# Norm weights applied as rows in one VectorE product, and 24 normed blocks transposed by DMA through a ring of six buffers instead of on TensorE

**Profile.** How to read it: one execution, slowest core, us unless ns; L and a number is a source line. 1 busy time by engine, 2 the same in 40 slices (tenths; PEclk the granted TensorE clock), 3 DMA queues, 4 the chain that set the end, 5 groups by cost and what they waited for, 6 DMA issues and landing times.

```text
span 699.6 us, 11587 instructions; the slowest of 8 cores (696.1 to 699.6 us)
## 1 busy us (share of the span) xinstructions
PE 675.2 (97%) x3704; PEld 322.3 (46%) x3704; DVE 446.3 (64%) x595; ACT 323.7 (46%) x631; POOL 190.1 (27%) x286
## 2 busy tenths in 40 slices
PE   2999899999999999999999999999999999999996
PEld 1454445444455445444444444444444444444442
DVE  4496857866656988888886132247777777733233
ACT  4364646454377666656655120125545545422112
POOL 3278302305101453543433000003434242320000
PEclk9999999999999999999999999999999999999999
DMA  8998636042986988864346033225444533002421
GB/s 189 199 212 226 186 135 214 0 162 90 172 271 183 154 148 140 151 107 89 60 68 121 6 135 121 101 110 106 76 78 73 86 65 61 1 3 88 145 99 61
DMA packets 23064, 82.08 MB, mean 117 GB/s; under 512 B 2955, under 2 KB 3467, under 8 KB 22749
## 3 DMA queue, kind: packets, MB, share of 16 engines
q0 software_dynamic: 9504, 35.26, 30.2%
q1 hardware_dynamic: 13357, 45.81, 19.4%
q10 hardware_dynamic: 144, 0.26, 0.1%
HBM read 98.19 MB, written 18.40 MB: 167 GB/s over the span
## 4 chain that ended last, share of the span: by engine, by line
PE 89%; DMA 9%; ACT 1%; POOL 0%; issue 0%; SPq 0%; DVE 0%; DVEq 0%; ACTq 0%; POOLq 0%
PE PS L322 53%; PE PS L404 30%; DMA slots<-w_str 5%; DMA regX<-xp 4%; PE PS L453 2%; PE PS L335 2%; PE PS L486 1%; POOL slots L1103 0%; PE PS L380 0%; SPq L1286 0%; ACT hbuf L556 0%; ACT hbuf L769 0%; ACT slots L780 0%; DVE slots L1048 0%; DVE regY L859 0%
## 5 line engine op out<-in xcount | busy, mean ns | idle before, releaser
L322 PE MATMUL PS<-h2T,slots 128*128 128x512 bf16 x1408 | 307.9, 379 | 0.0
L322 PEld LDWEIGHTS PS<-h2T,slots 128*128 128x128 bf16 x1408 | 136.2, 98 | 160.5
L715 ACT ACTIVATE regZ<-PS,cst_sb 128x1024 f32<-128x1024 f32 x88 | 106.0, 1204 | 124.0 <-PE PS L322 123.7
L993 DVE SCALAR_TENSOR_TENSOR regZ<-PS,cst_sb,regZ 128x1024 f32<-128x1024 f32 x88 | 112.9, 1283 | 51.0 <-ACT regZ L726 19.4
L404 PE MATMUL PS<-regY,regX 128*128 128x512 bf16 x660 | 144.6, 379 | 0.0
L1240 POOL TENSOR_TENSOR regX<-regZ 128x1024 bf16<-128x1024 f32 x44 | 87.7, 1993 | 190.2 <-ACT regZ L731 190.2
L322 PE MATMUL PS<-regY,slots 128*128 128x512 bf16 x512 | 116.8, 384 | 1.5 <-DVE regY L838 1.5
L998 DVE SCALAR_TENSOR_TENSOR regZ<-PS,cst_sb,regZ 128x1024 f32<-128x1024 f32 x88 | 113.0, 1284 | 6.7 <-DVE regZ L993 0.4
L404 PEld LDWEIGHTS PS<-regY,regX 128*128 128x128 bf16 x660 | 64.6, 98 | 79.5
L322 PEld LDWEIGHTS PS<-regY,slots 128*128 128x128 bf16 x512 | 49.5, 99 | 58.0 <-issue 4.5
L556 ACT ACTIVATE hbuf<-slots 128x1024 bf16<-128x1024 f32 x15 | 15.9, 1057 | 118.6 <-DVE slots L1032 118.6
(11 more groups left out here) (121 smaller groups left out, 486.3 us busy)
## 6 DMA issues: line engine op xcount, KB each, us to landing
slots<-w_str POOLq DMA_DIRECT2D x52, 512.0 KB, 6.4
regX<-xp SPq DMA_DIRECT2D x32, 512.0 KB, 5.0
x1d<-regX SPq DMA_DIRECT2D x16, 512.0 KB, 2.9
slots<-x1d SPq DMA_DIRECT2D x16, 512.0 KB, 3.3
yp<-slots SPq DMA_DIRECT2D x15, 512.0 KB, 2.8
regY<-w_down POOLq DMA_DIRECT2D x11, 512.0 KB, 7.1
regX<-w_out POOLq DMA_DIRECT2D x2, 1024.0 KB, 20.5
stf_sb<-st_ffn SPq DMA_DIRECT2D x1, 704.0 KB, 6.0
```

The costliest lines, as they stand in the source:

```text
L322: ins = e.matmul(out, lhsT=w[:, k, half * 128:(half + 1) * 128], rhs=rhsT[:, k, cols], start=k == 0, stop=k == 7)
L715: e.activation(out=t[:, h, 2:1026], in_=unit(where("up", H, j, h)), func=AF.Identity, scale=cc(C_FW + 3 * c), bias=cc(C_FB + c)).then_inc( ...
L993: e.scalar_tensor_tensor(out=t[:, h, 1:1025], in0=unit(u), scalar=cc(C_FW + 3 * c + 1), in1=t[:, h, 1:1025], op0=ALU.mult, op1=ALU.add).th ...
```

**Starting point.**

| what | value |
|---|---|
| median of 3 runs | 701.72 us (700.24 to 702.81) |
| profiled execution, its own time | 701.29 us |
| span of the slowest core in it | 699.6 us (cores: 696.1 to 699.6) |
| TensorE matmul busy | 675.2 us (97%), 3704 instructions |
| VectorE busy | 446.3 us (64%) |
| ScalarE busy | 323.7 us (46%) |
| GpSimd busy | 190.1 us (27%) |
| granted TensorE clock, slowest core | 0.996 |
| stages on the slowest core | output projections 2 and 3 from 183.5 us; up projection from 213.8 us |

**Computes.**

```python
def _rmsnorm(x, g):
    y = x * lax.rsqrt(jnp.mean(x * x, axis=-1, keepdims=True) + EPS)
    return y * g

h = _rmsnorm(x, norm_mix)
proj = h @ w_in                                  # 1024 -> 2048: u, gb, gc, v
a = pooled_means_minus_token(u) @ w_pool * pool_scale
b = gb * causal_conv3(gc * v)
x = x + concat([a, b]) @ w_out                   # 1024 -> 1024
h = _rmsnorm(x, norm_ffn)
up = h @ w_up                                    # 1024 -> 5632
val, gate = split(causal_conv3(up) + bias)
x = x + (silu(gate) * val) @ w_down              # 2816 -> 1024
y = _rmsnorm(x, norm_final)
```

**Modification.** The weights of both norms come in as 128 equal rows (`gmix`, `gffn`, 512 KB each). For x2, x3 and all 16 h blocks, VectorE makes inverse times weights times block in one scalar_tensor_tensor (`weigh`); ScalarE's scaled copy of h is gone. These 24 blocks are transposed by SyncE's `dma_start_transpose`, straight from a ring of six bf16 buffers to `hT` or `h2T`: no TensorE transposes, no PSUM bank, no VectorE product behind. x0, x1 and the decode rows stay on TensorE. The block computations of x2 move to pairs 4 to 7 of the input projection of t = 1. Two of the six buffers, and a third, lie in `regZ`, which the up projection also uses, so its step j = 2 waits for the last six transposes. On SyncE's queue the transposes stand between spills and loads.

```diff
-XTURN = ({2: 0, 4: 1, 5: 2, 6: 3},) + 2 * ({2: 0, 3: 1, 5: 2, 6: 3},)
-XSTAT = ({1: 0, 3: 1, 4: 2, 5: 3},) + 2 * ({1: 0, 2: 1, 4: 2, 5: 3},)
+XTURN = {2: 0, 4: 1, 5: 2, 6: 3}
+XSTAT = ({1: 0, 3: 1, 4: 2, 5: 3}, {4: 0, 5: 1, 6: 2, 7: 3}, {2: 0, 3: 1, 4: 2, 6: 3})
...
-        HB = [regZ[:, 5132:5644].bitcast(BF16), regZ[:, 5644:6156].bitcast(BF16), hbuf[3][:]]
+        HB = [hbuf[i][:] for i in range(3)] + [regZ[:, 5132:5644].bitcast(BF16), regZ[:, 5644:6156].bitcast(BF16), hbuf[3][:]]
...
+        FLIGHT = [f"{k}_{i}" for k in ("x2", "h0", "x3", "h1", "h2", "h3") for i in range(4)]
+        FLOWN = {n: q for q, n in enumerate(FLIGHT)}
...
@@ TensorE, in_proj @@
-                    if t >= 2 and p < 2:
-                        turn(f"h{t - 2}_{p + 2}", 6 + p)
-                    if t < 3 and p in XTURN[t]:
-                        i = XTURN[t][p]
-                        turn(ahead(t, i), 6 if t == 0 else 6 + i % 2)
+                    if t == 0 and p in XTURN:
+                        turn(ahead(t, XTURN[p]), 6)
@@ TensorE, out_proj @@
-                    if i >= 2:
-                        turn(f"h{t}_{i - 2}", 6 + i % 2)
-                    elif t == 3:
-                        turn(f"h2_{i + 2}", 6 + i % 2)
@@ TensorE, up_proj @@
-                                    e.wait_ge(*turned(f"h{t}_{q}"))
+                                    e.wait_ge(*flown(f"h{t}_{q}"))
...
-                    if H == 0 and j < 2:
-                        turn(f"h3_{j + 2}", 6)
@@ ScalarE, stats @@
+                elif name in FLOWN:
+                    q = FLOWN[name]
+                    if q >= 6:
+                        e.wait_ge(*flown(FLIGHT[q - 6]))
+                    else:
+                        e.wait_ge(*turned_ps("x1_3"))
@@ ScalarE, norm_h @@
-                e.wait_ge(*inverted(name))
-                e.activation(out=normed(name), in_=source(name), func=AF.Copy,
-                             scale=rs_all[:, NO[name]:NO[name] + 1]).then_inc(*h_scaled.now(name))
@@ ScalarE, tap0 @@
                     elif q == 2:
-                        e.wait_ge(*turned_ps("h3_3"))
+                        e.wait_ge(*h_scaled("h3_3"))
+                        for name in FLIGHT[-6:]:
+                            e.wait_ge(*flown(name))
@@ VectorE @@
+            def weigh(name):
+
+                n = NO[name]
+                invert(name)
+                e.wait_ge(*inverted(name))
+                if name == "h0_0":
+                    e.wait_ge(*l_gffn())
+                elif name == "x2_0":
+                    e.wait_ge(*l_gmix())
+                e.scalar_tensor_tensor(out=normed(name), in0=source(name), scalar=rs_all[:, n:n + 1],
+                                       in1=gffn_sb if name[0] == "h" else gmix_sb, op0=ALU.mult,
+                                       op1=ALU.mult).then_inc(*(h_scaled if name[0] == "h" else scaled).now(name))
@@ VectorE, out_proj @@
                 for i in range(4):
                     add_out(t, i)
-                    if i >= 2:
-                        turn(f"h{t}_{i - 2}")
-                    elif t == 3:
-                        turn(f"h2_{i + 2}")
-                    invert(f"h{t}_{i}")
+                    if t == 3 and i == 0:
+                        weigh("h2_3")
+                    elif i > 0:
+                        weigh(f"h{t}_{i - 1}")
...
+                if t != 2:
+                    weigh(f"h{t}_3")
@@ SyncE @@
+            def turn(t, i):
+
+                n = 4 * t + i
+                name = f"h{t}_{i}"
+                if n == 0:
+                    e.wait_ge(*d_new_s(0))
+                e.wait_ge(*h_scaled(name))
+                e.dma_start_transpose(out=h2T[:, :, n * 128:(n + 1) * 128],
+                                      in_=normed(name)).then_inc(*l_turn[FLOWN[name] % 6].now(name))
+
+            def turn_x(t, i):
+
+                name = f"x{t}_{i}"
+                if i == 0:
+                    e.wait_ge(*in_mm(t - 2, "gb", 3))
+                e.wait_ge(*scaled(name))
+                e.dma_start_transpose(out=hT[t % 2][:, :, i * 128:(i + 1) * 128],
+                                      in_=normed(name)).then_inc(*l_turn[FLOWN[name] % 6].now(name))
...
-            for i in range(4):
+            for i in range(3):
                 load_xn(f"x2_{i}")
             for i in range(4):
                 load_xr(0, i)
-            for i in range(3):
-                load_xn(f"x3_{i}")
+            e.wait_ge(*d_new_s(0))
+            e.wait_ge(*stc_new(3))
+            e.wait_ge(*b_new_s(3))
+            e.wait_ge(*cvsave_m(3))
+            e.dma_start(out=gmix_sb, in_=gmix[:, :]).then_inc(*l_gmix.now())
+            load_xn("x2_3")
+            for i in range(4):
+                turn_x(2, i)
+                if i < 3:
+                    load_xn(f"x3_{i}")
+            e.dma_start(out=gffn_sb, in_=gffn[:, :]).then_inc(*l_gffn.now())
             e.dma_start(out=stf_sb[:].rearrange("p a b c -> p (a b c)"), in_=st_ffn[:, :]).then_inc(*l_stf.now())
             for t in range(4):
                 for i in range(4):
                     spill(t, i)
+                    if i > 0:
+                        turn(t, i - 1)
                     if t < 3 and i > 0:
                         load_xr(t + 1, i - 1)
+                turn(t, 3)
                 if t < 3:
                     load_xr(t + 1, 3)
                 if t == 0:
                     store_small_states()
                     load_xn("x3_3")
+                    for i in range(4):
+                        turn_x(3, i)
```

More of the change, by code:

```diff
@@ L84, in build_nc @@
     gfin = din("gfin", [128, D])
+    gffn = din("gffn", [128, D])
+    gmix = din("gmix", [128, D])
     st_pool = din("st_pool", [128, 4 * NSEQ * 15])
@@ L206, in build_nc @@
         o += 128
-        assert o <= 5132
+        assert o <= 4108
+        gffn_sb = regZ[:, 4108:5132]
+        gmix_sb = regZ[:, 1088:2112]
         PS = es.enter_context(nc.psum_tensor("PS", [128, 8, TW], F32))
@@ L221, in sub @@
             return PS[:, 7, k * NSM:(k + 1) * NSM]
-        l_cst, l_xs, l_xs2, l_stp, l_stc, l_stf, l_gfin, l_wpool, l_wout0, l_wout1, l_wdown = (
-            sig(n, 16) for n in ("l_cst", "l_xs", "l_xs2", "l_stp", "l_stc", "l_stf", "l_gfin", "l_wpool",
+        l_cst, l_xs, l_xs2, l_stp, l_stc, l_stf, l_gfin, l_gffn, l_gmix, l_wpool, l_wout0, l_wout1, l_wdown = (
+            sig(n, 16) for n in ("l_cst", "l_xs", "l_xs2", "l_stp", "l_stc", "l_stf", "l_gfin", "l_gffn", "l_gmix", "l_wpool",
                                  "l_wout0", "l_wout1", "l_wdown"))
@@ L229, in build_nc @@
         l_xr = [sig(f"l_xr{i}", 16) for i in range(4)]
+        l_turn = [sig(f"l_turn{i}", 16) for i in range(6)]
         l_xd = [sig(f"l_xd{i}", 16) for i in range(NXD)]
@@ L238, in build_nc @@
                              "down_mm", "down_sm"))
-        squared, rooted, h_scaled, um_new, us_new, usave_m, u_head, u_new, usave = (
-            sig(n) for n in ("squared", "rooted", "h_scaled", "um_new", "us_new", "usave_m", "u_head", "u_new", "usave"))
+        squared, rooted, um_new, us_new, usave_m, u_head, u_new, usave = (
+            sig(n) for n in ("squared", "rooted", "um_new", "us_new", "usave_m", "u_head", "u_new", "usave"))
         gcs_new, cvsave_m, gc_new, cv_head, cvsave, conv0, conv0_s, wp_new, folded = (
@@ L245, in build_nc @@
             sig(n) for n in ("partial", "finished_act", "f_head", "f_tap0", "f_saved", "f_silu", "x3_new", "f_tap0_s", "f_silu_s"))
-        inverted, scaled, turned, xcv_new, cv_new, conv1, conv2, conv1_s, conv2_s, b_new, b_new_s = (
-            sig(n) for n in ("inverted", "scaled", "turned", "xcv_new", "cv_new", "conv1", "conv2", "conv1_s",
+        inverted, scaled, h_scaled, turned, xcv_new, cv_new, conv1, conv2, conv1_s, conv2_s, b_new, b_new_s = (
+            sig(n) for n in ("inverted", "scaled", "h_scaled", "turned", "xcv_new", "cv_new", "conv1", "conv2", "conv1_s",
                              "conv2_s", "b_new", "b_new_s"))
@@ L296, in normed, with flown @@
             n = seq(name)
-            return {"x": hbuf[3 if n == 3 else n % 3][:], "h": HB[n % 3], "y": hbuf[n % 2][:]}[name[0]]
+            if name in FLOWN:
+                return HB[FLOWN[name] % 6]
+            return hbuf[n % 2 if name[0] == "y" else 3 if n == 3 else n % 3][:]
+        def flown(name):
+            return l_turn[FLOWN[name] % 6](name)
         def ahead(t, i):
@@ L330, in turn @@
                 placed[("turn", name)] = b
-                e.wait_ge(*(h_scaled if name[0] == "h" and name != "hs" else scaled)(name))
+                e.wait_ge(*scaled(name))
                 if ("turn", b) in emptied:
@@ L356, in in_main @@
                     for i in range(4):
-                        e.wait_ge(*turned(f"x{t}_{i}"))
+                        e.wait_ge(*(turned if t < 2 else flown)(f"x{t}_{i}"))
                 for half, (kind, j) in enumerate(PAIRS[p]):
@@ L390, in in_proj @@
                     if t == 1:
```

(25 more changed lines are left out.)

**Effect.** The kernel now needs 0.67% less time.

The changed kernel took 696.6 us (median of 8 runs), against 701.46 us for the kernel before (8 runs, shared): a ratio of 0.9933, 95% interval 0.9913 to 0.9953. That is 4.9 us faster, about half of what TensorE alone was forecast to save. One of the eight runs, at 817 us with one die at a granted clock of 0.82 to 0.86, is in the median and left out of the ratio, as are one at 822.77 us and one at 725.90 us among the runs further down.

What follows compares the result with a forecast made beforehand. The prediction took TensorE to bound the kernel in this stretch, running the output projection without a gap from 183 us. Its sum was 701.7 - 10.6 (24 blocks off TensorE) + 2 (stalls) = 693 us, range 689 to 712 us.

Steps and rivals of the forecast that it cites:

- TensorE gains 0.44 us per block, 10.6 us in all: 24 transposed blocks leave TensorE, each costing it 0.44 us and not the 0.61 us its row spans: 10.6 us saved.
- The work taken off ScalarE and VectorE is worth nothing: ScalarE's scaled copies and VectorE's products on x2 and x3 go; neither engine bounds there, so no gain by itself.
- Stalls cost 2 us: Eight transposes from about 192 us hold back the t = 3 loads and the buffer release: 2 us of stalls.
- The loads of x for t = 3 come late behind the transposes: In output projections 2 and 3, already late loads of x fall behind transposes in nearly full DMA engines; within the 2 us.
- The buffers under step j = 2 are held a little too long: At the up projection's step j = 2, about 230 us, transposes delay the buffers' release a little; within the 2 us.
- A transpose takes 3 to 5 us: Estimate for one 256 KB bf16 block, half a spill, which lands in 3.6 us; no row priced a transpose.
- x2, x3, h0 and h1 have 10 us or more of slack: Transposes of these blocks were said to have 10 us or more to spare.
- The strongest rival: Serial DMA transposes of some 8 us or more hold up the last output projection: about 717 us; slower by over 0.5%: 0.24.

**Why the prediction was right, and where it missed.**

The time forecast was 693 us with a range of 689 to 712 us and 0.66 for faster; it came out at 696.6 us, in the range and faster by 0.7%. The direction and its reason held, one term of the sum did not.

- *TensorE gains 0.44 us per block, 10.6 us in all.* Right, a little high. The eight blocks of output projections 2 and 3 took 27.6 us from start to start, 30.3 us before with six transposed blocks among them, 0.45 us each. Over the longer stretch up to the up projection, TensorE's own time, without its waits and without what a lower clock cost, fell from 191.0 to 182.0 us, 0.41 us for each of 22 blocks. With 24 sets of transposes without use put back on TensorE it was 191.2 us again, and the kernel took 707.74 us (701.19 us for the kernel before on the same chip). This is the main cause of the measured gain: 24 transposed blocks off the engine that bounds the kernel.
- *The work taken off ScalarE and VectorE is worth nothing.* No gain from it was seen: with TensorE's transposes back, and that work still gone, the kernel was no faster than the one before but 6.6 us slower (about 5 us of it a wait that the experiment itself made, and the lower clock behind it).
- *Stalls cost 2 us.* This is the term that was mis-sized: 10.6 less 4.9 us makes 5.7 us. Its 2 us came from no row. As an estimate, 2.9 us of the 5.7 are idle time of TensorE that the first stretch gained in the median of the cores, 1.8 us are the slowest core, which was 3.5 us over the median of the cores where it had been 1.7 us over it, and 0.7 us are the price of a block, 0.41 for 0.44 us. It looked at the transposes alone. Three things were there. The second norm's weight rows, 512 KB that the new product reads, were loaded late and held VectorE 3.2 to 5.0 us; TensorE paid 0.2 to 2.0 us at about 107 us and 1.1 us more at 140 to 145 us, and both waits vanished when that load was moved forward. At 81 us TensorE waits 0.9 to 1.1 us on all cores for ScalarE to empty a PSUM unit, behind the new product on x2's first block, which takes VectorE 1.7 us where the scaled copy at the same place took 0.8 to 1.3 us; this cause is read from the trace, and no run moved that product. And step j = 2 of the up projection waits for the last six transposes: on the slowest core of the profiled execution the last one landed after 19.5 us, ScalarE waited 9.5 us and TensorE 4.3 us.
- *The loads of x for t = 3 come late behind the transposes.* They did, and VectorE waited 0.5 to 1.9 us for some of them, but it cost nothing: no TensorE wait stands in output projections 2 and 3. *The buffers under step j = 2 are held a little too long.* The stall came at that step, but not from these buffers. It was 0 us on five cores, 0.4 and 1.3 us on two, and 6.2 us (468.7 against 474.9 us from the up projection to the end of TensorE's work) on the slowest, which the metric counts. The two buffers that the up projection overwrites were free 5.6 us before ScalarE began to wait; it waited for the last transpose, which reads another buffer, because the kernel asks for all six. With the spills of t = 3 moved behind the last transposes this stall was gone on all cores and the kernel took 694.64 us.
- *A transpose takes 3 to 5 us.* Too low for the full stage: 3.0 us was the least seen, about 6 us the median there.
- *x2, x3, h0 and h1 have 10 us or more of slack.* No row stood behind this; TensorE never waited for one of these transposes. It said nothing of what the product in front of each transpose waits for, and there a loss was.

The strongest rival, transposes of 8 us or more one behind another, did not come: they overlapped, and all but the last landed within about 10 us of their issue. (Its sum was off, too: eight of 8 us from 192 us end at 256 us, which is 26 us after 230 us and gives the 717 us; 30 us would give 721 us.) But the last one did take 11 to 20 us from issue to landing. The Trainium skill, "DMA: Bandwidth & Descriptors", section "Queues, rings and completion order", says that on each DMA engine the descriptors of one ring are taken in ring order. By that rule the last transpose starts only behind the spills issued before it. That explains little of its time here: on the slowest core the last spill had landed 1.4 us after that transpose was issued, and the transpose took 18 us more. Two kernels had it land sooner. With the four spills behind it, the longest landing of a transpose fell from 11.3 to 19.5 us to 6.3 to 9.7 us. And in the run with the idle transposes on TensorE, whose blocks follow each other 0.44 us later, the last transpose landed within 3.1 to 3.7 us with the spills in their old place. So its time hangs on when it goes out and on the traffic it meets; which traffic makes it slow stays open.

With both weight loads early and the last spills late, the kernel took 691.55 us, 9.6 us under the 701.19 us of the kernel before on the same chip, where the changed kernel took 695.87 us. So most of the shortfall was the order of issue. The 1 us at 81 us was left.

**What to carry to other kernels.**

When a step is moved off the bounding engine, price not only the moved step but every operand that its replacement reads for the first time, and give that load a place in the queue before its first use; here one late 512 KB constant cost TensorE 1.3 to 3.1 us on every core, and the transposes themselves nothing on most of them. Where buffers of a DMA ring are shared with the next stage, wait only for the transfers that read the shared ones (read from the trace here, not tried), and put what nobody waits for (here spills) behind the last transfers that somebody does. Look at all cores: a wait that seven cores do not have is still the time. And when a reordering helps, check in the rows that it helped for the reason given; here it did not.

**What the runs showed of the hardware.**

A DMA transpose is dearer in DMA time than a plain transfer. The part of the page on the DMA queues, before and then after:

```profile
q1 hardware_dynamic: 13357, 45.81, 19.4%
```

```profile
q1 hardware_dynamic: 38989, 53.16, 27.3%
```

SyncE's queue took 19.4% of 699.6 us = 135.7 us of all 16 engines for 45.81 MB, and 27.3% of 698.3 us = 190.6 us for 53.16 MB. Of the 54.9 us more, the two weight rows (1.05 MB, at the 2.96 us per MB of before) are 3.1 us; the other 51.8 us are 2.2 us for each block of 0.26 MB, nearly three times what a plain transfer of that size takes by the same reckoning (0.78 us). Part of it may be crowding: GpSimd's queue, with the same 35.26 MB, went from 30.2% to 31.5%. If the plain transfers of SyncE's queue grew by the same 4%, 1.9 us are left for a block, an estimate. It also came with 25,600 more packets. The Trainium skill, "Advanced Engine Details and Errata", section "X-Bar Transpose (TRN2)", says that transposing DMAs are as fast as regular ones. These runs differ: a transpose of 256 KB landed in 3.0 us at best and some 6 us in the full stage, while 512 KB spills took 2.9 us in the median before. The measurement decides here.

A short wait of TensorE can cost more than its length. Windows of core 1 of the changed kernel around its wait at 236.91 us (us, PE busy, PEld, DVE, ACT, POOL; then the granted clock, DMA share, GB/s):

```profile
228.00:238.00 10.00, 6.23 (x42) 2.90 (x40) 2.23 (x2) 3.60 (x9) 1.41 (x1) 1.00 1.01 176
238.00:248.00 10.00, 9.52 (x51) 4.27 (x52) 9.69 (x16) 6.31 (x13) 5.56 (x10) 0.83 1.04 233
248.00:258.00 10.00, 10.00 (x62) 4.81 (x61) 8.54 (x13) 7.15 (x18) 4.41 (x6) 1.00 1.02 169
```

Behind 4.3 us of waits the granted clock was 0.83 over 238 to 248 us, a part of it at the lower of the two levels (1.2 GHz against 2.4 GHz), and the 32 matmuls that start at 238.49 us span 8.69 us where the next 32 span 7.07 us. The 1.6 us more belong to the price of the wait: 3.35 + 0.91 + 1.6 = 5.9 us of the 6.2 us that this core lost there. In other places a wait of 1.9 to 2.0 us was followed by a lower clock on one core (0.81 over 108.9 to 118 us, in the run with the late spills) and not on another (core 0 of the changed kernel: 2.00 us at 109.53 us, and full speed behind). Which of them it hits differs from core to core. A longer wait hit more: behind 3.3 to 3.4 us, in the run with the transposes put back, the clock fell on six cores of eight. The slowest core of the profile also lost 1.7 us at about 44 us, where the clock was 0.72 over 42 to 48 us behind a wait of 1.65 us for the norm of a block of x1; that wait stands in the kernel before too.
